# Two layers of a hybrid model: a hardware loop over the layers written out as two bodies

### Which function is being tuned?

```python
def reference(x, positions, ...):
    cos, sin = rope_tables(positions)
    for l in range(DEPTH):                      # DEPTH = 2
        h = rms_norm(x, norm_mix_g[l])
        proj = h @ w_in[l]
        ...
        y_a = moba_attention(aq[:, :, 0], ak[:, :, 0], av[:, :, 0])
        y_b = mamba2_ssd(s_z, s_xbc, s_dt, ...)
        y_c = mlstm_mixer(m_qk, m_v, m_i, m_f, m_o, ...)
        y_d = mla_attention(d_cq, d_ckv, d_kr, cos, sin, ...)
        x = x + jnp.concatenate([y_a, y_b, y_c, y_d], axis=-1) @ w_out[l]
        h2 = rms_norm(x, norm_ffn_g[l])
        x = x + hier_moe(h2, ..., moe_w_gate[l], moe_w_up[l], moe_w_down[l])
    return rms_norm(x, final_norm_g)
```

### Which lines change?

The loop becomes a loop of the generating Python program, so that the instructions of the body stand in the program twice, each with its layer as a constant. Semaphores and on-chip tensors get a suffix with the layer in their names (`named`), since names must be unique; sizes and lifetimes are as before.

```diff
+NAMED = [""]
+
+def named(name):
+    return name + NAMED[0]
...
-        self.done = ctx.enter_context(nc.semaphore(f"{block}_{engine}_done"))
-        self.known, self.prefix, self.n, self.seen = known, f"{block}/{engine}:", 0, {}
+        self.done = ctx.enter_context(nc.semaphore(named(f"{block}_{engine}_done")))
+        self.known, self.prefix, self.n, self.seen = known, named(block) + f"/{engine}:", 0, {}
...
-        with nc.Fori(0, L) as layer:
+        for layer in range(L):
+            NAMED[0] = f"_{layer}"
             mixers(nc, A, known, seen, layer, bank, C, ident_bf, neg_bf, cos_t, sin_t, rows1, rows2, par, pcol,
                    arena, x_tm, h_tm, ms, eps)
             moe(nc, A, known, seen, layer, bank, C, ccols, token_bf, order_bf, par, pcol, x_tm, h_tm, ms, eps)
+        NAMED[0] = ""
         final_norm(nc, A, known, seen, h_tm)
...
-            return ctx.enter_context(nc.sbuf_tensor(name, shape, dt))
+            return ctx.enter_context(nc.sbuf_tensor(named(name), shape, dt))
```

More of the change, by code:

```diff
@@ L227, in setup @@
         tensor, scalar, vector, gpsimd = steps = engine_steps(nc, ctx, known, "setup")
[L228 to L233, removed]
+        loaded = ctx.enter_context(nc.semaphore(named("setup_loaded")))
+        constants_in = ctx.enter_context(nc.semaphore(named("constants_in")))
+        x_in = [ctx.enter_context(nc.semaphore(named(f"x_in{i}"))) for i in range(NT)]
+        pos = ctx.enter_context(nc.sbuf_tensor(named("pos"), [P, T], I32))
+        ang = ctx.enter_context(nc.sbuf_tensor(named("ang"), [P, T], F32))
+        turn = ctx.enter_context(nc.sbuf_tensor(named("turn"), [P, T], F32))
         with nc.Block() as block:
@@ L294, in sb @@
         def sb(name, shape, dt=F32):
-            return ctx.enter_context(nc.sbuf_tensor(name, shape, dt))
+            return ctx.enter_context(nc.sbuf_tensor(named(name), shape, dt))
         tensor, scalar, vector, gpsimd = steps = engine_steps(nc, ctx, known, "mix")
-        sem = lambda n: ctx.enter_context(nc.semaphore(n))
+        sem = lambda n: ctx.enter_context(nc.semaphore(named(n)))
         par_in, up_in, x_kept, x_again, spare_zeroed, gain_in = (sem(n) for n in ("par_in", "up_in", "x_kept", "x_again", "spare_zeroed", "gain_in"))
@@ L1174, in route_and_experts @@
         tensor, scalar, vector, gpsimd = steps = engine_steps(nc, ctx, known, "moe")
[L1175 to L1179, removed]
+        router_in, h_stored = (ctx.enter_context(nc.semaphore(named(n))) for n in ("router_in", "h_stored"))
+        gu_in = [[ctx.enter_context(nc.semaphore(named(f"gu_in{slot}{part}"))) for part in range(2)] for slot in range(GU_AHEAD)]
+        down_in = [ctx.enter_context(nc.semaphore(named(f"down_in{slot}"))) for slot in range(DOWN_AHEAD)]
+        y_stored = [ctx.enter_context(nc.semaphore(named(f"y_stored{two}"))) for two in range(2)]
+        xe_in = [ctx.enter_context(nc.semaphore(named(f"xe_in{slot}"))) for slot in range(X_AHEAD)]
         sems = [router_in, h_stored, *(s for slot in gu_in for s in slot), *down_in, *y_stored, *xe_in]
@@ L1569, in one_pass @@
         tensor, scalar, vector, gpsimd = steps = engine_steps(nc, ctx, known, "pass")
-        loaded, gathered, stored = (ctx.enter_context(nc.semaphore(n)) for n in ("pass_loaded", "pass_gathered", "pass_stored"))
+        loaded, gathered, stored = (ctx.enter_context(nc.semaphore(named(n))) for n in ("pass_loaded", "pass_gathered", "pass_stored"))
         with nc.allow_low_precision(reason="token numbers are exact in float32 and as integers"), nc.Block() as block:
@@ L1651, in combine @@
         tensor, scalar, vector, gpsimd = steps = engine_steps(nc, ctx, known, "combine")
-        got = [ctx.enter_context(nc.semaphore(f"result_in{n}")) for n in range(2 * NT)]
+        got = [ctx.enter_context(nc.semaphore(named(f"result_in{n}"))) for n in range(2 * NT)]
         with nc.Block() as block:
@@ L1687, in final_norm @@
     with ExitStack() as ctx:
-        sb = lambda name, shape: ctx.enter_context(nc.sbuf_tensor(name, shape, F32))
+        sb = lambda name, shape: ctx.enter_context(nc.sbuf_tensor(named(name), shape, F32))
         g_row, o = sb("g_row", [P, D]), sb("o", [P, NT, D])
         tensor, scalar, vector, gpsimd = steps = engine_steps(nc, ctx, known, "final")
-        loaded, stored = (ctx.enter_context(nc.semaphore(n)) for n in ("g_loaded", "out_stored"))
+        loaded, stored = (ctx.enter_context(nc.semaphore(named(n))) for n in ("g_loaded", "out_stored"))
         with nc.Block() as block:
```

### Where does the old version spend its time?

The page is one execution under the profiler, slowest core; times in us unless marked ns, Lnnn a source line. Parts: engine busy times, 40 slices in busy tenths (PEclk is TensorE's granted clock), DMA queues, the critical chain, the costliest instruction groups (busy, mean ns, idle before and its releaser), DMA issues. The chain is left out here.

```text
span 1187.9 us, 12359 instructions
## 1 busy us (share of the span) xinstructions
PE 1011.3 (85%) x4288; PEld 692.1 (58%) x4289; DVE 641.2 (54%) x941; ACT 518.8 (44%) x886; POOL 249.4 (21%) x188
## 2 busy tenths in 40 slices
PE   2999999997896599999089999999979849999960
PEld 2787676554463466666077866764536527776630
DVE  5784244454323677776449723455361255777736
ACT  6545333536113365564254443345441125556622
POOL 1553213205000211110344331231230010111011
PEclk9999999999898799999588999999989968999985
DMA  5426001200205899993461721211030088999825
GB/s 189 167 96 259 36 19 71 106 1 27 98 1 226 333 348 414 418 418 154 171 221 72 249 80 44 71 36 71 1 124 0 36 322 331 407 410 412 360 83 206
DMA packets 45666, 210.47 MB, mean 177 GB/s; under 512 B 4256, under 2 KB 8608, under 8 KB 29216
## 3 DMA queue, kind: packets, MB, share of 16 engines
q1 hardware_dynamic: 38688, 184.45, 40.2%
q0 software_dynamic: 6912, 25.17, 5.8%
HBM read 171.85 MB, written 37.75 MB: 176 GB/s over the span
## 5 line engine op out<-in xcount | busy, mean ns | idle before, releaser
L1071 POOL TENSOR_TENSOR w_lo<-ring,w_hi 128x512 fp32r<-128x512 f32 x104 | 139.1, 1347 | 264.4 <-ACT w_hi L661 262.9
L1474 DVE TENSOR_TENSOR gu_lo<-w_gu,gu_hi 128x2048 fp32r<-128x2048 f32 x64 | 146.5, 2291 | 87.7 <-ACT gu_hi L1346 87.7
L415 PE MATMUL bank<-hT_hi,w_hi 128*128 128x512 f32 x416 | 175.8, 423 | 9.2 <-ACT conv L661 5.5
L415 PE MATMUL bank<-hT_lo,w_hi 128*128 128x512 f32 x416 | 164.1, 395 | 0.0
L415 PE MATMUL bank<-hT_hi,w_lo 128*128 128x512 f32 x416 | 164.0, 394 | 0.0
L1346 ACT ACTIVATE gu_hi<-w_gu 128x2048 fp32r<-128x2048 f32 x64 | 122.3, 1913 | 75.2 <-PE bank L1243 75.2
L1243 PE MATMUL bank<-w_down,hidT 128*128 128x512 f32 x256 | 115.4, 593 | 1.5 <-ACT hidT L1371 1.5
L1243 PE MATMUL bank<-gu_hi,xT_hi 128*128 128x512 f32 x256 | 105.3, 411 | 6.4 <-DVE xT_lo L1479 6.4
L1234 POOL DMA_INDIRECT xe<-h,idx x32 | 41.9, 1308 | 296.0 <-DVE ye L1541 213.6
L1243 PE MATMUL bank<-gu_hi,xT_lo 128*128 128x512 f32 x256 | 101.9, 398 | 0.0
L1243 PE MATMUL bank<-gu_lo,xT_hi 128*128 128x512 f32 x256 | 101.8, 397 | 0.0
(11 more groups left out here) (242 smaller groups left out, 1665.3 us busy)
## 6 DMA issues: line engine op xcount, KB each, us to landing
w_gu<-in_w_moe SPq DMA_DIRECT2D x64, 1024.0 KB, 11.0
w_down<-in_w_moe SPq DMA_DIRECT2D x32, 1024.0 KB, 7.2
ring<-in_w_in SPq DMA_DIRECT2D x24, 1024.0 KB, 4.8
y<-ye SPq DMA_DIRECT2D x32, 512.0 KB, 5.9
y<-zeros SPq DMA_DIRECT2D x2, 5120.0 KB, 19.9
residual<-arena SPq DMA_DIRECT2D x2, 2048.0 KB, 13.5
ring<-in_w_out SPq DMA_DIRECT2D x4, 1024.0 KB, 4.8
arena<-residual SPq DMA_DIRECT2D x2, 2048.0 KB, 8.0
```

Source lines behind the costliest of these rows:

```text
L415: return pe.matmul(out, lhsT, rhs, start=start, stop=stop, skip_group_check=True)
L1071: pool.tensor_tensor(w_lo[:, n % 2, HALF[part], :], ring[:, slot % 2, HALF[part], at:at + P], w_hi[:, n % 2, HALF[part], :].bitcast(F32), ...
L1474: tt(w_lo[:, part, :], w_gu[:, e % GU_AHEAD, part, :], w_hi[:, part, :].bitcast(F32), ALU.subtract).then_inc(vector.done, vector.step(f"w_ ...
```

### How fast was the old version?

| | us |
|---|---|
| median of 3 runs | 1184.79 |
| lowest, highest | 1184.33, 1187.8 |
| the profiled execution, its own time | 1190.14 |
| its span in the profile | 1187.9 |

### What happened to the run time?

Run time stayed within half a per cent, down by 0.44%.

The kernel with the two bodies written out takes 1180.36 us (median of 20 runs, 1177.86 to 1183.92) against 1185.36 us (median of 20 runs, 1182.87 to 1191.3) for the kernel before: a ratio of 0.9956, 95% interval 0.9944 to 0.9969. The medians differ by 5.0 us; by the ratio it is 5.2 us less, with an interval of 3.7 to 6.6 us. The profiled executions differ by more, 1190.14 to 1180.15 us (spans 1187.9 to 1178.4 us), since that of before was a long one.

What follows compares the result with a forecast made beforehand. TensorE was taken to bound most of the kernel, with a chain across engines setting the end of the way from layer 0 to layer 1. 1184.8 - 3.4 - 0.2 = 1181.2 us, range 1177.5 to 1185 us.

Steps and rivals of the forecast that it cites:

- TensorE waited for its instructions after the branch back: Entry of layer 1: the jump back costs TensorE 3.9 us, taken for instruction fetch; written out, entered as layer 0 is.
- 3.4 of the 3.9 us reach the end: Last normalisation to layer 1's first projection: 11.70 us falls to layer 0's 8.32, saving 3.4 us through to the end.
- Constant addresses, off the path, 0.2 us: SyncE: constant addresses spare some register work, said to be off the path; counted as 0.2 us saved.
- both layers' code was fetched already: Instruction queues: 0.85 MB, about 12,359 instructions, already covers both layers, so the longer program adds no traffic.
- The rival: Overflow-pass jump in each body lands in unfetched instructions: 3.9 us stall twice, 1189 us; chance of slower 0.06.

### Why was the prediction right?

Forecast: 1181.2 us, 1177.5 to 1185, with even chances of a gain above 0.3%. Measured: 1180.36 against 1185.36 us, ratio 0.9956 (0.9944 to 0.9969).

**Main cause: TensorE waited for its instructions after the branch back**, 3.9 us that straight code does not pay. The prediction read from the trace of before that TensorE began layer 1 4.81 us after the last normalisation and layer 0, which is not entered by a jump back, 0.91 us after it, and named 3.9 us as the price of the jump. Written out it starts at 0.77, 4.0 us earlier. Two kernels show that it is the jump back and the code behind it: with the loop kept and only the branch hinted, TensorE started at 1.53 us (that kernel took 1188.19 us, as its end grew by 4.6 us); with loops of one trip, which never jump back, at 1.16 (1179.56 us, 0.9946 of before). The trace has the branch instruction itself: in the kernel before TensorE's stands at 594.62 us and its next instruction at 598.50; with the hint they are 0.4 us apart, with loops of one trip 0.1. The transfers agree. DMA in the kernel before from 595.5 to 596.2 us, while TensorE stood still (columns: packets, MB, share of 16 engines):

```profile
q8 instruction: 1, 0.02, 12.0%
q14 instruction: 1, 0.01, 4.8%
```

After the barrier two queues fetch code, the 16 KB packet from 595.7 us on, and TensorE starts at 598.50. The written-out kernel moves nothing at all between its normalisation and its start. The Trainium skill, Runtime: NRT & Kernel Launch, section Instruction fetch mechanics, says that a taken branch to code outside the window that has been prefetched "forces a DMA fetch of the target page before execution can continue", and that long straight code streams; the trace agrees with both, 4.81 us against 0.77.

**That 3.4 of the 3.9 us reach the end** was too low; this term was mis-sized. The first projection of layer 1 went from 11.70 to 7.60 us after the normalisation, 4.1 us. The step behind the number was that layer 1 would be entered as layer 0 was in the kernel before, in 8.32 us, because the first weight load starts to matter. It does: ScalarE waits 0.65 us for it in the written-out kernel. But this load is itself issued earlier there, 1.12 us after the last VectorE instruction in place of 1.55, and it landed in 4.40 us in place of 4.70. These 0.43 and 0.30 us are the 0.7 that the forecast lacked.

**Constant addresses, off the path, 0.2 us** had size and reason wrong, and this is where the step above failed. They are on the path at both heads: layer 0, for which the forecast had no gain of its own, went from 8.32 to 7.72 us, 0.45 of it by the earlier issue and 0.16 by the landing. The landings scatter between the profiled executions (4.3 to 4.7 us at layer 0), so the part of the landing may be chance. Together the two heads gave 4.7 us where the forecast had 3.6.

**A table load of 1.28 us at the head of the loop's body** was not in the forecast, though the trace of before shows it. It is gone from there in the written-out kernel, but it explains no part of layer 0's gain: with loops of one trip it stood at the head of layer 0 again, and the first projection came at 7.75 us, against 7.72. In layer 1 of the kernel before it was on the path; with the loop kept and the table load moved ahead, 0.35 us came there and the kernel took 0.9992 of the time (0.9979 to 1.0004). Whether it would have cost anything in layer 1 with TensorE in time, no run separates.

**That both layers' code was fetched already** held: 66 packets of code before, 62 after. **The rival**, a stall at the jump past the overflow passes in each body, did not come: in layer 0, from VectorE's last copy of expert results to the first gather it is 5.78 us before and 5.79 after, and in layer 1 5.56 and 5.72, 0.2 us and no stall of 3.9.

**Not foreseen:** the part after the last normalisation became 1.2 us shorter (13.45 to 12.22). Of that 0.2 us is the earlier issue of the gain's load, 0.5 its landing (3.78 to 3.29 us), and the rest the end of the output stores (3.4 to 2.9 us each). With one-trip loops it was 12.78 us, with 3.7 us for that landing and 2.9 for the stores. The landing of the gain is scatter, then; why the stores end sooner wherever the loop is written out stays open, a matter of 0.5 us.

### What carries over to other kernels?

This hardware loop cost 4 us on TensorE at its one branch back, and it counted in full because TensorE is the first to work in the next pass; with two passes of 580 us that is 0.3%, and with shorter passes the same 4 us would be a larger share. Look in the timeline for an engine that starts late behind a barrier with "issue" as its reason. Then ask which wait will end last once it is early; here it was the first weight load, so its issue, with or without address registers, was worth 0.4 us at each head. A table load at the loop's head costs only where ScalarE does not wait for data behind it anyway. The prefetch hint took the stall from the branch back (4.81 to 1.53 us) and the end grew by 4.6 us: with one branch back and one exit it lost (1.0021 of before); whether it pays with more passes was not tried.

### What did the runs show of the hardware?

- The stall after the same branch differs by engine. In the kernel before, GpSimd and SyncE executed their next instruction 0.3 us after it and TensorE 3.9 us after it; ScalarE took 2.5 us in the kernel with the early table load, where its first instruction waits for nothing. The program executes 315 instructions on GpSimd, 575 on SyncE, 1,204 on ScalarE and about 9,080 on TensorE.
- The queue that by its volume carries TensorE's code moves packets of 16 KB (0.62 MB in 38 packets); the other engines' moves 8 KB (0.23 MB in 28), some of them singly, as the one at 1183.9 us. The section of the Trainium skill just named, Instruction fetch mechanics, has refills in 16 KiB blocks for each engine; the trace agrees for the one queue and has 8 KB for the other.
- The granted clock from the last normalisation to the first projection was 0.55 in before and 0.77 in the written-out kernel, between the levels of 1.2 and 2.4 GHz; TensorE had stood idle for 31.7 and 27.9 us. The 32 transposes took 6.43 and 5.00 us.
- One and the same body took 562 and 570 us in one execution of the kernel with one-trip loops, as the clock was 0.96 and 0.94. A gain of 5 us is therefore read from short stretches of two traces and from many runs, not from two spans.
